# RMSNorm's per-token factor moved behind the matmuls in a two-layer encoder trunk

**Profiler page.** How to read it: one execution, slowest core, us unless ns; L and a number is a source line. 1 busy time by engine, 2 the same in 40 slices (tenths; PEclk the granted TensorE clock), 3 DMA queues, 4 the chain that set the end, 5 groups by cost and what they waited for, 6 DMA issues and landing times.

```text
span 1476.6 us, 19682 instructions
## 1 busy us (share of the span) xinstructions
PE 1415.0 (96%) x6618; PEld 1178.1 (80%) x6618; DVE 1164.6 (79%) x1349; ACT 995.0 (67%) x1254; POOL 1.6 (0%) x13
## 2 busy tenths in 40 slices
PE   5988999989988999999999999999999999999995
PEld 5867788878678888888788888878888888888884
DVE  5785555466775987998799799789979879988995
ACT  4474444344654887877787777777868877878783
POOL 0000000000000000000000000000000000000000
PEclk9999999999996999999999999999999999999998
DMA  8505545473165998999699899879979989997960
GB/s 292 191 23 189 188 171 177 151 260 115 58 228 185 367 383 313 366 376 383 253 383 378 310 372 386 335 292 399 383 290 386 381 307 363 381 389 284 399 237 30
DMA packets 155445, 419.05 MB, mean 284 GB/s; under 512 B 4992, under 2 KB 10880, under 8 KB 147456
## 3 DMA queue, kind: packets, MB, share of 16 engines
q1 hardware_dynamic: 155392, 418.45, 76.1%
HBM read 417.39 MB, written 1.05 MB: 283 GB/s over the span
## 4 chain that ended last, share of the span: by engine, by line
PE 90%; DVE 4%; issue 2%; ACT 1%; DMA 1%; SPq 1%; DVEq 0%; ACTq 0%
PE psum L1231 27%; PE psum L1233 27%; PE psum L1232 27%; PE psum L1393 2%; PE psum L1458 2%; DVE w_lo L827 1%; DMA raw<-in_w_in 1%; PE psum L1352 1%; PE psum L1272 1%; PE psum L1376 1%; DVE x L1154 0%; PE psum L1362 0%; PE psum L1309 0%; PE psum L1301 0%; PE psum L1509 0%
## 5 line engine op out<-in xcount | busy, mean ns | idle before, releaser
L827 DVE TENSOR_TENSOR w_lo<-raw,w_hi 128x1024 fp32r<-128x1024 f32 (+2 forms) x454 | 528.4, 1208 | 125.6 <-ACT w_hi L552 122.4
L552 ACT ACTIVATE w_hi<-raw 128x1024 fp32r<-128x1024 f32 (+2 forms) x454 | 463.0, 1048 | 150.9 <-PE psum L1233 139.4
L827 DVE TENSOR_TENSOR w_lo<-arena,w_hi 128x1024 fp32r<-128x1024 f32 x336 | 392.7, 1220 | 28.5 <-ACT w_hi L552 25.8
L552 ACT ACTIVATE w_hi<-arena 128x1024 fp32r<-128x1024 f32 x336 | 345.8, 1059 | 47.7 <-PE psum L1233 44.9
L1231 PE MATMUL psum<-w_hi,g_hi 128*128 128x512 f32 x896 | 355.6, 397 | 4.5 <-DVE w_lo L827 4.5
L1233 PE MATMUL psum<-w_hi,g_lo 128*128 128x512 f32 x896 | 350.0, 391 | 0.0
L1232 PE MATMUL psum<-w_lo,g_hi 128*128 128x512 f32 x896 | 349.7, 390 | 0.0
L1231 PE MATMUL psum<-w_hi,y_hi 128*128 128x512 f32 x536 | 209.3, 390 | 2.5 <-DVE y_lo L1002 2.5
L1233 PE MATMUL psum<-w_hi,y_lo 128*128 128x512 f32 x536 | 208.8, 390 | 0.0
L1232 PE MATMUL psum<-w_lo,y_hi 128*128 128x512 f32 x536 | 208.6, 389 | 0.0
L1231 PEld LDWEIGHTS psum<-w_hi,g_hi 128*128 128x128 f32 x896 | 169.7, 189 | 38.6 <-DVE w_lo L827 5.4
(11 more groups left out here) (175 smaller groups left out, 927.3 us busy)
## 6 DMA issues: line engine op xcount, KB each, us to landing
raw<-in_moe_w_gate SPq DMA_DIRECT2D x28, 2048.0 KB, 9.2
raw<-in_moe_w_up SPq DMA_DIRECT2D x28, 2048.0 KB, 9.8
arena<-in_moe_w_up SPq DMA_DIRECT2D x28, 2048.0 KB, 9.9
arena<-in_moe_w_down SPq DMA_DIRECT2D x28, 2048.0 KB, 9.5
arena<-in_moe_w_gate SPq DMA_DIRECT2D x28, 2048.0 KB, 9.7
raw<-in_moe_w_down SPq DMA_DIRECT2D x28, 2048.0 KB, 9.2
raw<-in_w_in SPq DMA_DIRECT2D x6, 2048.0 KB, 15.5
raw<-in_ffn_w_gate SPq DMA_DIRECT2D x5, 2048.0 KB, 7.8
```

What stands on the lines that cost most here:

```text
L552: sc.activation(dst, src, ACT.Copy).then_inc(hi_ready, 1)
L827: ve.tensor_tensor(lo, src, hi, ALU.subtract).then_inc(lo_ready, 1)
```

**Old kernel.**

| | before |
|---|---|
| time, median of 3 runs | 1474.83 us (1474.65 to 1477.2) |
| span of the profiled execution | 1476.6 us |
| TensorE matmul busy | 1415.0 us, 96% |
| VectorE busy | 1164.6 us, 79% |
| ScalarE busy | 995.0 us, 67% |
| DMA, mean over the span | 284 GB/s, 419.05 MB |
| chain of waits, share by engine | PE 90%, DVE 4%, issue 2%, ACT 1%, DMA 1% |

**Task.**

```python
def rmsnorm(x, g, eps=NORM_EPS):
    y = xf * lax.rsqrt(jnp.mean(xf * xf, axis=-1, keepdims=True) + eps)
    return y * g

for l in range(DEPTH):                       # DEPTH = 2
    h = rmsnorm(x, norm_mix[l])
    proj = h @ w_in[l]                       # 1024 x 1952: q, k, v, c_q, c_kv, k_rope
    ...                                      # differential attention and latent attention, 4 heads each
    x = x + jnp.concatenate([o_da, o_ml], axis=-1) @ w_out[l]
    h = rmsnorm(x, norm_ffn[l])
    x = x + (swiglu(h, ...) if l % 2 == 0    # dense, 2816 wide
             else moe_swiglu(h, ...))        # top 2 of 8 experts, each 3584 wide, softmax gates
return rmsnorm(x, norm_final)
```

**Modification.** The gain and the per-token factor r are taken apart. What is transposed is x itself, by halves of its columns (`turn_x`), each half as soon as its residual adds are done; the norm weight, which lies along the partitions there, is a per-partition scale of the PSUM read-out into hT_hi and hT_lo. The factor r is applied to the matmuls' results: as a scale in the copies of `rest` and of v, in RoPE tables multiplied by r for the DA heads, in the SiLU's input scale and the product with `up`, and on the router's logits. Norms 3 and 4 still write the scaled h (`scaled`), for the gather and the output. The attention output is transposed into other buffers (`oT_hi`, `oT_lo`, over the g and y buffers). The gains of the first four norms are loaded as 32 rows and transposed once. The last down product of the dense FFN is done by halves of the columns and by token block, with the first `turn_x` of norm 2 between.

Cut to its core; left out are semaphore declarations, renamed arguments and the counts that follow from them.

```diff
-        g_hi = sb("g_hi", [P, KC, P], F32R)
-        g_lo = sb("g_lo", [P, KC, P], F32R)
+        g_flat = [sb(f"g_{n}", [P, KC * P], F32R) for n in ("hi", "lo")]
+        g_hi, g_lo = (a[:, :].rearrange("p (c s) -> p c s", c=KC) for a in g_flat)
         y_hi = sb("y_hi", [P, D], F32R)
         y_lo = sb("y_lo", [P, D], F32R)
         aT_hi, aT_lo = (a[:, :].rearrange("p (c t) -> p c t", c=FB // P) for a in (y_hi, y_lo))
+        oT_hi = [g_flat[0][:, :].rearrange("p (c t) -> p c t", c=KC // 2), aT_hi]
+        oT_lo = [g_flat[1][:, :].rearrange("p (c t) -> p c t", c=KC // 2), aT_lo]
         gain = [sb(f"gain{i}", [P, D]) for i in range(2)]
+        gain_cols = sb("gain_cols", [P, 2 * DEPTH * KC])
+        r_cos, r_sin = (gain[1][:, i * P:(i + 1) * P].rearrange("p (t c) -> p t c", t=TOKS) for i in range(2))
+        gain_rows = gain[1][0:2 * DEPTH * KC, 2 * P:3 * P]
...
+            for k in range(2 * DEPTH):
+                sp.dma_start(gain_rows[k * KC:(k + 1) * KC, :],
+                             norms_v[k].rearrange("(c p) -> c p", p=P)).then_inc(gain_rows_loaded, 16)
...
-                    sc.wait_ge(x_added, {1: 2, 2: 3, 3: 6, 4: 7}[k])
+                    sc.wait_ge(x_added, {1: 4, 2: 8, 3: 12, 4: 13}[k])
...
+            def turn_x(k, half):
+                for b in range(2 * half, 2 * half + 2):
+                    sc.wait_ge(x_turned, 4 * k + b + 1)
+                    for c in range(2 * b, 2 * b + 2):
+                        ins = sc.activation(hT_hi[:, c, :], bank[b][:, c % 2 * S:(c % 2 + 1) * S], ACT.Copy,
+                                            scale=gain_cols[:, KC * k + c:KC * k + c + 1])
+                    ins.then_inc(xT_hi, 1)
...
+                sc.wait_ge(r_ready, 2 * l + 1)
                 for t in range(TOKS):
-                    ins = sc.activation(rest[:, t, :], bank[t][:, 0:REST], ACT.Copy)
+                    ins = sc.activation(rest[:, t, :], bank[t][:, 0:REST], ACT.Copy, scale=norm_r[:, t:t + 1])
...
-                    ins = sc.activation(v_da[:, t, :], bank[6 + t], ACT.Copy)
+                    ins = sc.activation(v_da[:, t, :], bank[6 + t], ACT.Copy, scale=norm_r[:, t:t + 1])
...
-                turn(3 * l + 1, 0)
+                turn(l)
                 high(place, range(18, 24))
                 nxt = (Place, ExpertPlace)[l](UNIT0[l] + LAYER_UNITS, TILE0[l] + LAYER_TILES)
-                high(nxt, range(AHEAD))
+                high(nxt, range(3))
+                turn_x(2 * l + 1, 0)
+                high(nxt, range(3, AHEAD))
+                turn_x(2 * l + 1, 1)
                 norm(2 * l + 1)
-                turn(3 * l + 2, 0)
...
+                if isinstance(fb_count, int) and fb_count == 1:
+                    sc.wait_ge(r_ready, 2)
                 for t in range(toks):
-                    ins = sc.activation(silu[toks][:, t, 0:cols], bank[t][:, 0:cols], ACT.Silu)
+                    ins = sc.activation(silu[toks][:, t, 0:cols], bank[t][:, 0:cols], ACT.Silu,
+                                        scale=norm_r[:, t:t + 1] if toks == TOKS else 1.0)
...
+            sc.wait_ge(gains_ready, 1)
+            turn_x(0, 0)
+            high(Place(0, 0), [0], REST)
+            turn_x(0, 1)
+            high(Place(0, 0), range(1, 4), REST)
             norm(0)
-            turn(0, 4, range(2))
-            high(Place(0, 0), [0], REST)
-            turn(0, 4, range(2, 4))
-            high(Place(0, 0), range(1, 4), REST)
             high(Place(0, 0), [4, 5])
...
+            for half in range(2):
+                turn_x(2, half)
+            norm(2)
             high(Place(UNIT0[1], TILE0[1]), [4])
-            norm(2)
-            turn(3, 4)
...
+                sc.wait_ge(h_ready, ROUTED_H + 2 * (t + 1))
...
-                    ve.wait_ge(x_added, {1: 2, 2: 4, 3: 6}[k])
+                    ve.wait_ge(x_added, 4 * k)
                 ve.tensor_tensor_reduce(h[:, 1, :], x[:, 1, :], x[:, 1, :], 1.0 / D, 0.0, ALU.mult, ALU.add,
                                         mean_sq[:, 1:2]).then_inc(sq_ready, 1)
                 ve.wait_ge(sd_ready, k + 1)
-                chain(ve.reciprocal(norm_r[:, :], norm_sd[:, :]))
-                ve.wait_ge(gain_loaded[k % 2], 16 * (k // 2 + 1))
-                if k == 0:
-                    ve.wait_ge(x_loaded[0], 16)
+                ve.reciprocal(norm_r[:, :], norm_sd[:, :]).then_inc(r_ready, 1)
+                ve.wait_ge(r_ready, k + 1)
+            def scaled(k, gain_no):
+                ve.wait_ge(gain_loaded[gain_no], 16)
                 for g in range(4):
-                    t, half = (g % 2, g // 2) if k < 4 else (g // 2, g % 2)
+                    t, half = g // 2, g % 2
                     part = slice(half * 512, (half + 1) * 512)
                     ve.scalar_tensor_tensor(out=h[:, t, part], in0=x[:, t, part], scalar=norm_r[:, t:t + 1],
-                                            in1=gain[k % 2][:, part], op0=ALU.mult, op1=ALU.mult).then_inc(h_ready, 1)
-            def turn(k, first_bank, parts=range(4)):
-                for g in parts:
-                    ve.wait_ge(tT_hi, 4 * k + g + 1)
-                    t, c = g % 2, 4 * (g // 2)
-                    at = (slice(None), slice(c, c + 4), slice(t * P, (t + 1) * P))
-                    ve.tensor_tensor(hT_lo[at], bank[first_bank + g].rearrange("p (c t) -> p c t", c=4),
-                                     hT_hi[at].bitcast(F32), ALU.subtract).then_inc(tT_lo, 1)
-            def rotate(dst, src, t, heads, half, at):
-                cos = cos_t[:, t, at:at + 2 * half].unsqueeze(1).to_broadcast([P, heads, 2 * half])
-                sn = [sin_t[:, t, at + i * half:at + (i + 1) * half].unsqueeze(1).to_broadcast([P, heads, half])
+                                            in1=gain[gain_no][:, part], op0=ALU.mult, op1=ALU.mult).then_inc(h_ready, 1)
+            def turn(l):
+                for g in range(4):
+                    ve.wait_ge(tT_hi, 4 * l + g + 1)
+                    t, half = g % 2, g // 2
+                    at = (slice(None), slice(None), slice(t * P, (t + 1) * P))
+                    ve.tensor_tensor(oT_lo[half][at], bank[g].rearrange("p (c t) -> p c t", c=4),
+                                     oT_hi[half][at].bitcast(F32), ALU.subtract).then_inc(tT_lo, 1)
+            def turn_x(k, half):
+                for b in range(2 * half, 2 * half + 2):
+                    ve.wait_ge(xT_hi, 4 * k + b + 1)
+                    for c in range(2 * b, 2 * b + 2):
+                        ins = ve.scalar_tensor_tensor(out=hT_lo[:, c, :], in0=bank[b][:, c % 2 * S:(c % 2 + 1) * S],
+                                                      scalar=gain_cols[:, KC * k + c:KC * k + c + 1],
+                                                      in1=hT_hi[:, c, :].bitcast(F32), op0=ALU.mult, op1=ALU.subtract)
+                    ins.then_inc(xT_lo, 1)
+            def scaled_tables():
+                r = norm_r[:, :].unsqueeze(2).to_broadcast([P, TOKS, DA_DIM])
+                ve.tensor_tensor(r_cos[:, :, :], cos_t[:, :, 0:DA_DIM], r, ALU.mult)
+                chain(ve.tensor_tensor(r_sin[:, :, :], sin_t[:, :, 0:DA_DIM], r, ALU.mult))
+            def rotate(dst, src, t, heads, half, at, tables=None):
+                cos_of, sin_of = tables or (cos_t, sin_t)
...
+                                 (r_cos, r_sin))
...
+                scaled_tables()
...
-                turn(3 * l + 1, 0)
+                turn(l)
                 low(place, range(18, 24))
                 nxt = (Place, ExpertPlace)[l](UNIT0[l] + LAYER_UNITS, TILE0[l] + LAYER_TILES)
                 low(nxt, [0])
@@ -981,18 +1024,24 @@
                     ve.wait_ge(unit_used, place.used(19 + 4 * n))
                     for t in range(TOKS):
                         xs = x[:, t, n * 512:(n + 1) * 512]
-                        ins = ve.tensor_tensor(xs, xs, bank[4 + 2 * n + t], ALU.add)
-                    ins.then_inc(x_added, 1)
+                        ve.tensor_tensor(xs, xs, bank[4 + 2 * n + t], ALU.add).then_inc(x_added, 1)
                     if n == 0:
-                        low(nxt, range(1, AHEAD))
+                        low(nxt, range(1, 3))
+                    turn_x(2 * l + 1, n)
+                    if n == 0:
+                        low(nxt, range(3, AHEAD))
                 norm(2 * l + 1)
-                turn(3 * l + 2, 0)
...
-                    ins = ve.tensor_tensor(act[toks][:, t, 0:cols], silu[toks][:, t, 0:cols], bank[up_banks[t]][:, 0:cols], ALU.mult)
+                    out, gated, up = act[toks][:, t, 0:cols], silu[toks][:, t, 0:cols], bank[up_banks[t]][:, 0:cols]
+                    if toks == TOKS:
+                        ins = ve.scalar_tensor_tensor(out=out, in0=up, scalar=norm_r[:, t:t + 1], in1=gated,
+                                                      op0=ALU.mult, op1=ALU.mult)
+                    else:
+                        ins = ve.tensor_tensor(out, gated, up, ALU.mult)
...
+            ve.wait_ge(gains_turned, 1)
```

(192 more changed lines are left out.)

21 lines of the change are left out of this document (7 added, 14 removed).

**Effect.** Run time went down by 1.2%.

| | before | after |
|---|---|---|
| time, median | 1474.74 us (1473.34 to 1477.2, 4 runs) | 1457.7 us (1457.03 to 1458.59, 4 runs) |
| ratio, 95% interval | | 0.988 [0.9863, 0.9897] |
| profiled execution: time / span | 1477.2 / 1476.6 us | 1457.23 / 1455.5 us |
| TensorE matmul busy | 1415.0 us, 96% | 1404.9 us, 97% |
| chain of waits | PE 90%, DVE 4% | PE 90%, DVE 5% |

The kernel is 17.0 us faster by the medians. The two traces differ by 21.1 us, as the execution traced before was the slowest of its four.

A forecast was written before the change was run, and what follows sets the result against it. TensorE was taken to idle behind the serial norm chain between matmul stages. Minus 6.8 (dense FFN), 4.2 (second projection) and 3.8 (router) sum to minus 14.8, from 1474.8 to 1460; predicted 1460.5 us, between 1456 and 1466.

The forecast's parts named there:

- The bubble ahead of the dense FFN closes, minus 6.8 us.: Norm 1: minus 7.7 idle, plus 1.9 for sixteen quick transposes, and about 1 for the faster restart: minus 6.8 us.
- 0.215 us a matmul: Ahead of the dense FFN: one unit of 12 such matmuls, 2.6 us, outlasts the two adds of 1.30.
- Ahead of the second projection four weight splits hold the first add; half of 8.8 us, minus 4.2.: Norm 2: VectorE's splits precede the first add; one add and a few transposes stay exposed; half gained, minus 4.2 us.
- The held last product group: Ahead of the second projection: it waits for the first half's adds and transposes; part of the minus 4.2 us estimate.
- Ahead of the router minus 3.8, as VectorE's squares, factor and scalings set the end.: Norm 3: matmuls start about 4 us sooner, but VectorE does this work before reading the logits: minus 3.8 us.
- About 1 us for the restart at norm 1.: Ahead of the dense FFN: TensorE restarts slowly after idling; the faster restart is estimated at about 1 us gain.
- The gain might turn into DMA waits in the expert stage: Rival: experts starting sooner wait for weights, added DMA issues and VectorE work remain: 1476 us; chances 0.03 within 0.2%, 0.02 slower.
- At the start nothing.: At the kernel's start: no gain counted, because weights arrive late there in any case.

The follow-up runs named there:

- its five variants: The changed kernel with factor wait (1475.54 us), wait plus fillers (1468.87), no transposes by halves (1469.62), no halves but adds first (1457.9), or old-order last down product (1457.62).
- the one with the plain down product: Changed kernel with the dense FFN's last down product back in unit by unit order, norm 2's transposes all behind it: 1457.62 us.

**Why the forecast came out right, and where its reasons were off.**

The forecast was 1460.5 us (1456 to 1466); measured were 1457.7. The main cause of the gain is that TensorE no longer waits for RMSNorm's factor between two matmul stages. With that wait put back at norms 1, 2 and 3 (ahead of the dense FFN, of the second layer's projection and of the router), and nothing else changed but that the second half of x is transposed ahead of the dense FFN's first matmuls, the kernel took 1475.5 us, the old kernel's time (1475.6 measured beside it). With the wait left out and all transposes of x behind the stage's last matmul, it took 1457.9 us.

The 17.8 us between the waiting kernel and the changed one have two parts. With the same waits, but TensorE kept busy through them by 32 throwaway transposes each, the kernel took 1468.9 us. So about 11 us are the waits themselves, and about 6 us (6.7 by the medians, 5.9 with each kernel taken against the old one measured beside it) are the slow clock behind them: the granted clock in the 7.7 us behind norm 1 was 0.60 without the fillers, with matmuls at 0.43 us, the 1.2 GHz level, and 1.00 with them, at 0.23, the 2.4 GHz level. This split is that of the waiting kernel. The old kernel's gap at norm 1 was longer (7.66 against 6.2 us) and fewer slow matmuls followed it (granted clock 0.86), as its sixteen transposes stood in the slow time, at 0.23 us each.

- **"The bubble ahead of the dense FFN closes, minus 6.8 us."** The bubble closed, and no wait of norm 1 is left on the chain. From the first matmul of w_out, the attention's output projection, to the last down product of the dense FFN the stage became 5.4 us shorter in the trace of the changed kernel, and 6.9 us in that of a kernel which differs only in the order of that down product, behind this stage. The first met a stretch at 0.72 of the clock at 150 us, the second stood at 1.00 in it. The size was right, but the larger part did not need all of the mechanism. The forecast had half of the transposes run inside the matmuls before. (Its 0.215 us a matmul is a mean that counts short transposes in; these matmuls go 0.23 us apart, which changes nothing here.) With all transposes of x behind the stage's last matmul, and the adds ahead of all other work of VectorE, the stage was still 5.2 us shorter than before. So the transposes by halves are worth 1.7 us here at full clock, and nothing that the whole time shows (1457.9 us without them).
- **"Ahead of the second projection four weight splits hold the first add; half of 8.8 us, minus 4.2."** The stage became 4.6 us shorter, and the splits do hold the add (3.83 us ahead of it in the chain). The held last product group was no part of the gain: with the down product back in its old order, that time was 9.4 us in both, and the whole kernel 1457.6. The half was an estimate, and that it came so near is partly luck.
- **"Ahead of the router minus 3.8, as VectorE's squares, factor and scalings set the end."** Measured minus 4.5. VectorE's chain does set the end; the router's 32 matmuls dropped off it. They start 1.8 us behind the stage's last matmul instead of 7.4, and the first half of them goes at 0.11 us each instead of 0.21.
- **"About 1 us for the restart at norm 1."** At this norm it was right: the first 96 matmuls of the dense FFN took 23.2 us in the old kernel and 22.1 us behind the 3.3 us gap of the kernel with all transposes behind the last matmul, at a granted clock of 1.00. The same term was put at nothing behind norm 2, and there it was 0.8 us: the second layer's projection took 46.1 us before and 45.3 us after. Where TensorE waits for the factor without fillers the term is larger, 24.9 us for the same 96 matmuls. The Trainium skill, "TensorE: Matmul & The Clock Gate", section "What's actually happening", says that the array's clock is gated to one of two rates by how busy it has been, and that the same kernel shows a different number of slow matmuls from run to run. The traces here agree on both: 0.43 and 0.23 us for the same matmul, and one stage, unchanged between two kernels, 1.5 us longer in one of them.
- **"The gain might turn into DMA waits in the expert stage" (rival, 1476 us).** It did not. TensorE was idle for 2.6 of 536.5 us there, and the DMA share was 0.94 against 0.93.
- **"At the start nothing."** The first w_out matmul starts at 103.2 us against 103.6: nothing.

The three stages are together 14.4 us shorter in the traces, and the medians are 17.0 apart. Of the other 2.6 us, 0.8 are the projection behind norm 2. The rest stays open. The one trace of the old kernel is the longest of its four runs, and from the gather to the end it took 1019.2 us, against 1015.6 to 1017.0 in the traces of the changed kernel and its five variants. Two pauses of TensorE there lasted 2.2 and 2.4 us instead of 1.3 to 1.6. Whether they belong to the old kernel or to this one execution was not tested.

**What to carry to other kernels.**

A per-token factor of a norm commutes with the matmul behind it. Applied at the read-out, it removes squares, root and scaling from between two matmul stages. This can be worth more than the length of the wait, where slow matmuls follow it: in the kernel that waits, about 11 us of waits and 6 us of slow matmuls. Finer interleaving should be tried only once the chain of waits shows that nothing else holds the add: here the product by parts was worth nothing, and the transposes by halves 1.7 us of one stage and nothing that the whole time shows. When instructions are moved on one engine, look at what stands ahead of them in the other engines' programs, too.

**What the runs showed of the hardware.**

- Idle gaps filled with throwaway transposes left TensorE's next matmuls at 0.23 us each instead of 0.43: 34 instead of 21 in the 7.7 us behind a 6 us wait, and about 6 us of the whole over three such waits.
- A gap of 3.3 us that held sixteen transposes, with 1.2 us idle, left the matmuls behind it at 0.23 us; one of 6.2 us with eight transposes in it was followed by over 5 us at 0.43.
- An order of instructions can cost more than the work: with the transposes moved behind the product, VectorE's second adds came 5 us later because two weight splits (2.36 us) and a read-out (1.66 us) stood ahead of them in its program. With the splits and adds first at norms 1 and 3 the kernel was 11.7 us faster (1457.9 against 1469.6). The Trainium skill, "TensorE: Matmul & The Clock Gate", section "Architectural detail: the array is 16× 32×32, not 1× 128×128", calls the queues of ScalarE and VectorE strict FIFO, first in, first out; this trace agrees.
- The attention part of layer 0, the same code in both kernels, took 32.6 us at a granted clock of 1.00 in the changed kernel and 33.6 us at 0.95 in the one with the plain down product.
